# Another order of the heads, and a place of their own for the first splits, in the first output projection

### What is the reference?

```python
def first_block(x, p, attn_norm, w_in, ...):
    h = x
    a = rmsnorm(h, attn_norm[i])
    proj = a @ w_in[i]
    aq, af, ai, ag, bq, bk, bv, bf, cq, ck, cv = jnp.split(proj, split_idx, axis=-1)
    oa = hgrn2_mixer(aq, af, ai, ag, lbs[i], hgrn_onorm[i])              # heads 0 to 3
    ob = fox_mixer(bq, bk, bv, bf, fox_bf[i], fox_qnorm[i], fox_knorm[i])  # heads 4 to 9
    oc = moba_mixer(cq, ck, cv, moba_qnorm[i], moba_knorm[i], slopes)      # heads 10 to 15
    h = h + jnp.concatenate([oa, ob, oc], axis=-1) @ w_out[i]
    c = rmsnorm(h, ffn_norm[i])
    h = h + conv_ffn(c, w_gate[i], w_up[i], conv_w[i], conv_b[i], w_down[i])
    ...
```

### Which lines change?

The heads' order in the output projection becomes 4 to 11, 0 to 3, 12 to 15. The two sums are over the first twelve heads and over the last four. The splits of the first four blocks are written to `fs`, a stretch of on-chip memory that lies over operands of the recurrent heads (hence the wait for `h_v` 60); the later ones go to `AH`, `AL`, as before. The first three splits are given out inside `QK1`, after its tile 21 of 24. The turns of the next stage (`early`) come after other tiles of the last sum.

```diff
+            sb("below_fs", 6144, FR, ph)
+            fs = sb("fs", 2048, FR, ph)
+            FS = [[fs[:, i * 512 + j * 256:i * 512 + j * 256 + 256] for j in range(2)] for i in range(4)]
...
-        order1, order2 = list(range(16)), list(range(8, 16)) + list(range(8))
+        order1, order2 = list(range(4, 12)) + list(range(4)) + list(range(12, 16)), list(range(8, 16)) + list(range(8))
...
-        seq = (by_cols(w1v, 0, 16) + two(w1fm, 0, 37) + by_cols(wo1, 0, 8) + by_cols(wo1, 8, 16) + two(wgu, 0, 88)
+        seq = (by_cols(w1v, range(16)) + two(w1fm, 0, 37) + by_cols(wo1, order1[0:12]) + by_cols(wo1, order1[12:16]) + two(wgu, 0, 88)
...
 # ScalarE
+            def mix1(q, n):
+                if n == 1:
+                    e.wait_ge(h_v, 60)
+                if n == 5:
+                    e.wait_ge(s_u, U["WO1"])
+                e.wait_ge(*out1_done(q))
+                cp(FS[n - 1][0] if n < 5 else AH[:, q, :], OUT1[q]).then_inc(s_mxh, 1)
+
+            need1 = mixed(tasks, have1, order1, [], mix1)
+
             def sink_heads(i, u):
                 projected[0] += i % 2
+                if i == 21:
+                    assert order1[0] in have1
+                    need1(order1[0])
...
-            def mix1(q, n):
-                if n == 1:
-                    e.wait_ge(s_u, U["WO1"])
-                e.wait_ge(*out1_done(q))
-                cp(AH[:, q, :], OUT1[q]).then_inc(s_mxh, 1)
-
-            need1 = mixed(tasks, have1, order1, [], mix1)
-            rows(U["WO1"], order1[0:8], 2, tasks, need1, unit, nothing)
-            rows(U["WO1"] + 16, order1[8:16], 2, tasks, need1, unit,
+            rows(U["WO1"], order1[0:12], 2, tasks, need1, unit, nothing)
+            rows(U["WO1"] + 24, order1[12:16], 2, tasks, need1, unit,
...
 # VectorE: mix1, need1 and sink_heads likewise
+            def mix1(q, n):
+                e.wait_ge(s_mxh, n)
+                h1, l1 = FS[n - 1] if n < 5 else (AH[:, q, :], AL[:, q, :])
+                low(l1, OUT1[q], h1).then_inc(s_mxl, 1)
...
 # TensorE
-            def early(m, at):
+            def early(m, at, step=2):
 
-                return lambda ch, n: [flip(m, n - at), flip(m, n - at + 1)] if ch == 1 and n in (at, at + 2) else None
+                return lambda ch, n: [flip(m, 2 * ((n - at) // step) + i) for i in range(2)] if ch == 1 and n in (
+                    at, at + step) else None
 
-            for n in range(2):
-                rows(U["WO1"] + 16 * n, order1[8 * n:8 * n + 8], 2, tasks, need1,
-                     row_unit(2 + 2 * n, 8, act_lhs, lambda ch, k: ch or e.wait_ge(s_mxl, made1.index(k) + 1),
-                              lambda ch, j, n=n: wo1_free(8 * n + 4 * ch + j)), nothing, early(1, 4) if n else None)
+            def out1_lhs(k, t):
+                n, r = made1.index(k), slice(t * 128, (t + 1) * 128)
+                return (FS[n][0][:, r], FS[n][1][:, r]) if n < 4 else act_lhs(k, t)
+
+            for n, ks in enumerate((order1[0:12], order1[12:16])):
+                rows(U["WO1"] + 24 * n, ks, 2, tasks, need1,
+                     row_unit(2 + 2 * n, len(ks), out1_lhs, lambda ch, k: ch or e.wait_ge(s_mxl, made1.index(k) + 1),
+                              lambda ch, j, n=n: wo1_free(8 * n + 4 * ch + j)), nothing, early(1, 2, 1) if n else None)
             tasks.drain()
```

More of the change, by code:

```diff
@@ L310, in build @@
         with ExitStack() as ph:
+            sb("below_fs", 6144, FR, ph)
+            fs = sb("fs", 2048, FR, ph)
+            FS = [[fs[:, i * 512 + j * 256:i * 512 + j * 256 + 256] for j in range(2)] for i in range(4)]
+        with ExitStack() as ph:
             ar2 = sb("ar2", 3136, at=ph)
@@ L445, in build, with by_cols @@
         s_h5, s_ot, s_f0, s_fin = [sem(f"s_{k}") for k in ("h5", "ot", "f0", "fin")]
-        order1, order2 = list(range(16)), list(range(8, 16)) + list(range(8))
+        order1, order2 = list(range(4, 12)) + list(range(4)) + list(range(12, 16)), list(range(8, 16)) + list(range(8))
         def two(src, n0, n1):
             return [src[i, :, j * 1024:(j + 1) * 1024] for i in range(n0, n1) for j in range(2)]
-        def by_cols(src, k0, k1):
-            return [src[k, :, c * 1024:(c + 1) * 1024] for c in range(2) for k in range(k0, k1)]
-        seq = (by_cols(w1v, 0, 16) + two(w1fm, 0, 37) + by_cols(wo1, 0, 8) + by_cols(wo1, 8, 16) + two(wgu, 0, 88)
-               + by_cols(wdn, 0, 44) + by_cols(plp, 0, 2) + by_cols(plg, 0, 16)
+        def by_cols(src, ks):
+            return [src[k, :, c * 1024:(c + 1) * 1024] for c in range(2) for k in ks]
+        seq = (by_cols(w1v, range(16)) + two(w1fm, 0, 37) + by_cols(wo1, order1[0:12]) + by_cols(wo1, order1[12:16]) + two(wgu, 0, 88)
+               + by_cols(wdn, range(44)) + by_cols(plp, range(2)) + by_cols(plg, range(16))
                + [w2v[k, :, :] for k in range(16)] + two(w2fm, 0, 37)
-               + by_cols(wo2, 8, 12) + [wo2[q, :, c * 1024:(c + 1) * 1024] for c in range(2) for q in order2[4:16]] + two(wq, 0, 16)
+               + by_cols(wo2, order2[0:4]) + by_cols(wo2, order2[4:16]) + two(wq, 0, 16)
                + two(dn, 0, 128) + two(up, 0, 128))
@@ L1503, in _ @@
             fm_tiles(U["QK1"], 24, tasks, unit, sink_heads)
[L1505 to L1511, removed]
+            rows(U["WO1"], order1[0:12], 2, tasks, need1, unit, lambda ch, t, c, u: add(2 + ch, t, 2 * ch + c, u))
+            rows(U["WO1"] + 24, order1[12:16], 2, tasks, need1, unit, lambda ch, t, c, u: add(4 + ch, t, 2 * ch + c, u))
             tasks.drain()
```

### What did one profiled run look like?

How to read it: one execution, slowest core, us unless ns; L and a number is a source line. 1 busy time by engine, 2 the same in 40 slices (tenths; PEclk the granted TensorE clock), 3 DMA queues, 4 the chain that set the end, 5 groups by cost and what they waited for, 6 DMA issues and landing times.

```text
span 3088.5 us, 44063 instructions
## 1 busy us (share of the span) xinstructions
PE 3031.9 (98%) x17646; PEld 2697.6 (87%) x17646; DVE 2317.9 (75%) x3450; ACT 1670.7 (54%) x2469; POOL 468.4 (15%) x316
## 2 busy tenths in 40 slices
PE   8999999999999999999999999989999999999999
PEld 7999878888888888889897789989999988888887
DVE  4477667777776455557666579989998898999996
ACT  5454555444444345454464545579985555555544
POOL 1000000000000000000000000123323333666560
PEclk9999999999999999999999999999999999999999
DMA  6543445555555655555344657778889999999996
GB/s 208 189 158 127 129 157 176 187 185 187 187 185 189 196 190 189 187 172 178 121 137 144 204 177 228 268 259 295 291 301 351 357 352 353 409 395 383 389 383 238
DMA packets 199211, 726.79 MB, mean 235 GB/s; under 512 B 22240, under 2 KB 22368, under 8 KB 198496
## 3 DMA queue, kind: packets, MB, share of 16 engines
q1 hardware_dynamic: 161280, 585.44, 55.5%
q0 software_dynamic: 37360, 136.79, 12.1%
q10 hardware_dynamic: 368, 1.75, 0.2%
HBM read 719.24 MB, written 4.19 MB: 234 GB/s over the span
## 4 chain that ended last, share of the span: by engine, by line
PE 92%; DVE 4%; DMA 2%; ACT 2%; issue 0%; SPq 0%; ACTq 0%; DVEq 0%
PE b L2045 91%; DVE wlo L1233 2%; DMA raw<-in_dn 1%; DVE ar L1222 1%; PE b L2053 1%; ACT ar L617 0%; DVE hsb L1954 0%; ACT whi L621 0%; ACT oh L617 0%; DMA raw<-in_w1v 0%; DVE ar L1230 0%; DMA raw<-in_up 0%; DVE ar L1799 0%; DMA raw<-in_wq 0%; DVE ar L1892 0%
## 5 line engine op out<-in xcount | busy, mean ns | idle before, releaser
L1233 DVE TENSOR_TENSOR wlo<-raw,whi 128x1024 fp32r<-128x1024 f32 x1030 | 1251.1, 1221 | 493.2 <-ACT whi L621 489.8
L2045 PE MATMUL b<-aa,whi 128*128 128x256 f32 (+2 forms) x6080 | 1609.0, 342 | 5.7 <-DVE wlo L1233 5.4
L621 ACT ACTIVATE whi<-raw 128x1024 fp32r<-128x1024 f32 x1030 | 1075.2, 1055 | 677.4 <-DMA raw<-in_up 178.6
L2045 PE MATMUL b<-aa,wlo 128*128 128x256 f32 (+1 forms) x4896 | 1280.2, 269 | 0.0
L2045 PEld LDWEIGHTS b<-aa,whi 128*128 128x128 f32 x6080 | 1052.1, 190 | 87.9 <-issue 15.2
L2045 PEld LDWEIGHTS b<-aa,wlo 128*128 128x128 f32 x4896 | 929.9, 190 | 10.2
L2045 PE MATMUL b<-whi,asb 128*128 128x512 f32 x1092 | 366.2, 389 | 1.4 <-DVE ex L1222 1.3
L2045 PE MATMUL b<-whi,aa 128*128 128x512 f32 x1088 | 348.3, 397 | 13.5 <-DVE aa L1233 6.8
L607 POOL DMA_INDIRECT aaf<-in_up,ex x128 | 263.0, 2055 | 167.3 <-DVE aaf L1230 163.9
L2045 PE MATMUL b<-wlo,asb 128*128 128x512 f32 x728 | 283.2, 389 | 0.0
L2045 PEld LDWEIGHTS b<-whi,aa 128*128 128x128 f32 x1088 | 206.3, 190 | 59.5 <-DVE aa L1233 7.4
(11 more groups left out here) (178 smaller groups left out, 2659.0 us busy)
## 6 DMA issues: line engine op xcount, KB each, us to landing
raw<-in_dn SPq DMA_DIRECT2D x256, 512.0 KB
raw<-in_up SPq DMA_DIRECT2D x182, 512.0 KB
raw<-in_wgu SPq DMA_DIRECT2D x176, 512.0 KB
raw<-in_wdn SPq DMA_DIRECT2D x88, 512.0 KB
raw<-in_w1fm SPq DMA_DIRECT2D x74, 512.0 KB
raw<-in_w2fm SPq DMA_DIRECT2D x74, 512.0 KB
raw<-in_wo SPq DMA_DIRECT2D x64, 512.0 KB
hsb<-in_up SPq DMA_DIRECT2D x44, 512.0 KB
```

The costliest lines, as they stand in the source:

```text
L621: return e.activation(o, i, ACT.Copy)
L1233: return e.tensor_tensor(o, a, high.bitcast(F32), ALU.subtract)
L2045: return e.matmul(o, l, r, start=start, stop=stop)
```

### How fast was the old version?

| what | before |
|---|---|
| median of 3 runs | 3094.58 us (3092.97 to 3095.61) |
| profiled execution, its own time | 3091.24 us |
| its span | 3088.5 us |
| TensorE (PE) busy | 3031.9 us, 98% |
| weight loads of TensorE (PEld) busy | 2697.6 us, 87% |
| VectorE (DVE) busy | 2317.9 us, 75% |
| ScalarE (ACT) busy | 1670.7 us, 54% |
| GpSimd (POOL) busy | 468.4 us, 15% |
| DMA | 726.79 MB, mean 235 GB/s |

### What happened to the run time?

The kernel needs nearly the same time, 0.30% less.

| what | before | changed |
|---|---|---|
| median of 8 runs each | 3094.70 us (3090.84 to 3098.34) | 3085.13 us (3082.82 to 3088.08) |
| ratio to before | | 0.9970 (95% interval 0.9961 to 0.9978) |
| span of the profiled execution | 3088.5 us | 3081.4 us |
| PE busy | 3031.9 us | 3030.2 us |

The account below looks back on a forecast made before the run. TensorE was taken to bound the kernel where the change acts, stopping only for late splits. 6.0 + 2.4 - 1.1 = 7.3 us, so 3094.6 becomes 3087.3 us, with 8 chances in 10 for 3084.3 to 3090.8 us.

Parts of the forecast that it names:

- The stop at the start: Start of first output projection: removing TensorE's 4.34 us wait for splits and about 1.7 us of slow matmuls gains 6.0 us.
- the two reasons given: First output projection: first blocks are heads with attention long finished; their splits go to memory the matmuls do not read.
- The late heads: Output projection: last four heads behind 24 weight tiles instead of 16, 2.4 us gained; eighth block just made, 1.1 us charged.
- The way to end slower: Eighth block puts head work ahead of weight splits; three 6 us stops give 3104 us; slower by over 0.2%: 0.04.
- Passing through to the end: After the output projection: what TensorE gains there should pass through to the kernel's end; sum 7.3 us.

### Why was the prediction right, and where it was off?

**The cause.** The kernel became 9.6 us faster (interval 7 to 12) because TensorE, the engine that sets the time of this stage, lost most of its waits for split activations (6.8 us in three waits before, 1.1 us in one after) and the half clock behind the longest. In the traces the stage, from the last transposes of the QKV projection to the first matmul of the next stage, became 8.92 us shorter: some 6 us (5.9 to 6.2) by the stop at its start, the rest (2.7 to 3.0 us) mainly by the late heads. The forecast was 7.3 us in all.

**The stop at the start: forecast 6.0 us, measured 5.9 to 6.2 us.** The prediction said that TensorE waits 4.34 us for the first splits and then runs some matmuls at half clock for 1.7 us more. The size is right. With the new order alone the 4.34 us wait and a granted clock of 0.57 over the next 4 us were still there, and the stage was 5.94 us longer than in the changed kernel; with the new place as well, but the splits handed out at the old moment, it was 6.09 us longer. Before against changed, up to the eleventh matmul of the stage, it is 6.19 us; in those three traces the clock came back a little later or sooner. In the changed kernel the clock stays at 1.00 through that stretch.

**What removed the stop: not the two reasons given.** The prediction credited the gain to finished heads coming first and to a place that the QKV matmuls do not read. A kernel with both, but with the splits handed out at the old moment, kept the whole stop. What is needed besides is to hand the splits out inside the QKV projection, which the prediction did not name, so its 6.0 us came out right for a kernel whose deciding step it left out. It had named VectorE's queue as a cause of the wait, without saying which of tile and queue comes last. With the place alone ScalarE's copies started at 366.56 us, yet VectorE's subtraction started at 373.15 us, against 373.20 us before, because the last scaling of the QKV projection and the work of the heads stand ahead of it in program order. In the changed kernel it starts at 355.46 us, ahead of that queue; the new place permits that, since the old tile is still being read then. The Trainium skill, in "TensorE: Matmul & The Clock Gate", section "Architectural detail: the array is 16× 32×32, not 1× 128×128", says that VectorE's and ScalarE's queues are strictly first in, first out. The traces agree: whether the first high parts were copied from 366.56 us on (new place) or from 369.04 us on (kernel before), the subtraction started behind the same work at about 373.2 us.

**The late heads: forecast 2.4 - 1.1 = 1.3 us, measured 2.7 to 3.0 us. This is the term that was mis-sized.** The mechanism was right: two waits of 1.05 and 1.38 us went, and one of 1.05 us came for the block of softmax head 7. With the sums over eight and eight heads put back, those waits of 1.05 and 1.38 us returned and the stage was 3.45 us longer. (The prediction has the last four heads behind 16 weight tiles; those tiles were the 21st to 24th of the stage, so they stood behind 20 and moved by four.) The prediction added up only the idle time of the rows. A wait costs more than that: start to start, across one of them in the kernel before (446.14 to 447.68 us), it is 1.54 us, where transposes and the next matmul otherwise start 0.24 us apart, so the listed 1.05 us cost 1.30 us. The row that it is counted from, in the kernel before:

```profile
446.14 0.49 PE L2053 MATMUL b<-ident,ar 128*128 128x128 f32 x3
```

Taking the one wait of 1.05 us out of the changed kernel shortened the stage by 1.29 us, the same amount, in one trace. By this reading the three waits taken away at the heads' blocks and between the two sums (0.27, 1.05 and 1.38 us listed) cost 0.44, 1.30 and 1.62 us; less 1.31 us for the one that came, 2.05 us are explained. The 0.27 us wait, for VectorE's additions between the two sums, was in the trace before and not in the sum. The transposes for the next stage, now in groups of 8 and 24 instead of 8, 8 and 16, take 0.36 us less from their starts to those of the matmuls behind them (3.33 against 3.69 us); why was not tested. Of the 2.73 us that are left when the stop is counted as 6.19 us, some 0.3 us stay open.

**The way to end slower did not come.** The eighth block did make VectorE and ScalarE run a round of head work early, as the prediction feared, but TensorE waited 1.05 us once, its clock stayed at 1.00, and the profile lists no wait of it for a weight split in this stage.

**Passing through to the end: right for the first half, not whole in the traces.** The first down-projection matmul came at 970.1 us instead of 979.3 us, and the last DMA issue for the weights of the second block's projections at 1605.9 us instead of 1615.0 us, still 9.1 us sooner. The profiled spans differ by 7.1 us only. A clock drop at about 1625 us, in code that the change does not touch, took 1.55 us, but the kernel before lost 0.7 us more than the changed one right behind it, as the last section shows, so about 0.8 us of the missing 2 us went there; the rest went in small steps, both ways, behind it, and was not traced to a cause. The medians of eight runs differ by 9.6 us.

### What carries over to other kernels?

When an engine waits for an operand, look at what stands ahead of the producing instruction in its own queue as well as at what its buffer waits for: in this kernel a free buffer earned nothing while the subtraction stood behind 4.2 us of other work. Price a wait by the distance between the starts around it, not by its idle time alone, and add what the clock takes afterwards. When work finishes late by a fixed number of rounds, let the loop use it as late as the sum permits, and expect the next-latest item to become the new tight one.

### What did the runs show of the hardware?

The same wait does not always cost the clock. In the second block, in code that no kernel here changes, TensorE waits 1.98 us for a tile that VectorE writes (`ar`). The row itself, before and changed, in TensorE's timeline:

```profile
1634.17 1.15 PE L2045 MATMUL b<-ar,ones 128*128 128x256 f32 x6 [1.98 <-DVE ar L1222]
```

```profile
1625.08 2.08 PE L2062 MATMUL b<-ar,ones 128*128 128x256 f32 x6 [1.98 <-DVE ar L1234]
```

And the windows of 4 us that start there, before and then changed:

```profile
1634.17:1638.17 4.00, 4.00 (x32) 3.94 (x33) 4.00 (x5) 2.29 (x3) 0.00 (x0) 1.00 0.24 91
```

```profile
1625.08:1629.08 4.00, 4.00 (x19) 3.82 (x20) 4.00 (x5) 2.28 (x3) 0.00 (x0) 0.58 0.22 82
```

The wait is 1.98 us in both, and yet the granted clock is 1.00 behind one and 0.58 behind the other, which then gets through 19 matmuls in 4 us instead of 32. From this row to the first matmul on `gs` it is 11.09 us before (1634.17 to 1645.26) and 12.64 us changed (1625.08 to 1637.72), 1.55 us more. Of the six traces here, four show the drop at this wait (granted clock 0.57 or 0.58) and two do not (1.00); one of the two is the kernel before, the other the changed one with the block of softmax head 7 asked for later. The three traces with the 4.34 us wait at the start of the output projection all show a drop behind it.

The matmul on `gs` has itself waited 4.20 us, and all six traces show a drop behind that. It is not equally long. The windows of 4 us that start there, before and then changed:

```profile
1645.26:1649.26 4.00, 4.00 (x9) 3.14 (x10) 2.71 (x5) 3.53 (x8) 0.00 (x0) 0.50 0.00 0
```

```profile
1637.72:1641.72 4.00, 4.00 (x11) 3.20 (x12) 2.71 (x5) 3.53 (x8) 0.00 (x0) 0.62 0.00 0
```

The same matmul on `gs` a little later starts 5.74 us after the first before (1645.26 to 1651.00) and 5.02 us changed (1637.72 to 1642.74), so 0.72 us of the 1.55 us come back. "TensorE: Matmul & The Clock Gate" in the Trainium skill says, under "What's actually happening", that the watch that sets the clock runs freely and does not restart with the kernel, and that the point of change therefore varies; four drops in six at the same code agree with that, though they do not show the reason. With 1.55 us lost at one place and 0.72 us regained at the next, such drops may be a part of the up to 7 us between executions of one kernel, and they are a reason to compare stretches inside the traces when a change is worth a few microseconds.
